# Row statistics of the first block taken from the turned input instead of from loaded rows

**Trace summary.** How to read it: one execution, slowest core, us unless ns; L and a number is a source line. 1 busy time by engine, 2 the same in 40 slices (tenths; PEclk the granted TensorE clock), 3 DMA queues, 4 the chain that set the end, 5 groups by cost and what they waited for, 6 DMA issues and landing times. The chain is left out here.

```text
span 1940.6 us, 21165 instructions; the slowest of 8 cores (1907.2 to 1940.6 us)
## 1 busy us (share of the span) xinstructions
PE 1652.3 (85%) x8369; PEld 1353.4 (70%) x8369; DVE 1038.8 (54%) x1441; ACT 546.8 (28%) x804; POOL 411.0 (21%) x530
## 2 busy tenths in 40 slices
PE   5899999999966887865799569899999666669997
PEld 5788888888855663115688458788888565569996
DVE  4510031222208815996565368689998646745444
ACT  4521101011002212004444245333332233244342
POOL 0111000000004734995000144211111134200000
PEclk9899999999987988987889879999999878889999
DMA  7742111111019975740443444222222194236552
GB/s 238 217 98 71 49 33 44 33 33 33 1 40 206 221 157 150 260 139 2 123 149 112 159 124 131 73 68 83 78 93 89 55 248 120 81 116 217 186 173 98
DMA packets 128523, 223.18 MB, mean 115 GB/s; under 512 B 27636, under 2 KB 73892, under 8 KB 127140
## 3 DMA queue, kind: packets, MB, share of 16 engines
q1 hardware_dynamic: 101608, 154.18, 27.8%
q0 software_dynamic: 15488, 52.96, 8.3%
q10 hardware_dynamic: 11328, 14.68, 3.3%
HBM read 177.25 MB, written 44.54 MB: 114 GB/s over the span
## 5 line engine op out<-in xcount | busy, mean ns | idle before, releaser
L113 PE MATMUL fc_ps<-fc_x_hi,fc_w_hi 128*128 128x512 f32 (+1 forms) x800 | 309.8, 387 | 3.1 <-DVE fc_x_lo L119 3.1
L113 PE MATMUL fc_ps<-fc_x_hi,fc_w_lo 128*128 128x512 f32 (+1 forms) x800 | 309.1, 386 | 0.0
L113 PE MATMUL fc_ps<-fc_x_lo,fc_w_hi 128*128 128x512 f32 (+1 forms) x800 | 309.1, 386 | 0.0
L1930 DVE SCALAR_TENSOR_TENSOR mc_acc<-mc_ps,mc_taps,mc_acc 128x488 f32<-128x488 f32 (+2 forms) x324 | 216.6, 669 | 20.7 <-DVEq L1935 6.0
L113 PE MATMUL mc_ps<-m_h_hi,mc_w_hi 128*128 128x512 f32 (+1 forms) x480 | 175.5, 366 | 7.5 <-DVE mc_w_lo L119 6.1
L113 PEld LDWEIGHTS fc_ps<-fc_x_hi,fc_w_hi 128*128 128x128 f32 x800 | 154.5, 193 | 32.0 <-issue 3.2
L113 PEld LDWEIGHTS fc_ps<-fc_x_lo,fc_w_hi 128*128 128x128 f32 x800 | 154.2, 193 | 29.3
L113 PEld LDWEIGHTS fc_ps<-fc_x_hi,fc_w_lo 128*128 128x128 f32 x800 | 154.2, 193 | 29.4
L113 PE MATMUL mc_ps<-m_h_lo,mc_w_hi 128*128 128x512 f32 (+1 forms) x480 | 174.6, 364 | 0.0
L113 PE MATMUL mc_ps<-m_h_hi,mc_w_lo 128*128 128x512 f32 (+1 forms) x480 | 174.4, 363 | 0.0
L119 DVE TENSOR_TENSOR fc_w_lo<-fc_wt,fc_w_hi 128x1024 fp32r<-128x1024 f32 x24 | 29.2, 1225 | 176.1 <-ACT fc_w_hi L316 176.0
(11 more groups left out here) (396 smaller groups left out, 3421.4 us busy)
## 6 DMA issues: line engine op xcount, KB each, us to landing
y_yt<-in_w_ada_dram SPq DMA_DIRECT2D x12, 2048.0 KB, 9.1
fc_wt<-in_w_mix_dram SPq DMA_DIRECT2D x24, 512.0 KB, 4.9
ff_wg<-in_w_gate_dram SPq DMA_DIRECT2D x22, 512.0 KB, 5.9
ff_wg<-in_w_up_dram SPq DMA_DIRECT2D x22, 512.0 KB, 6.7
ff_wd<-in_w_down_dram SPq DMA_DIRECT2D x22, 512.0 KB, 4.6
st_xc<-s_xbc SPq DMA_DIRECT2D x17, 640.0 KB, 9.2
m_x_rows<-in_w_mix_dram SPq DMA_DIRECT2D x20, 512.0 KB, 3.9
s_xbc<-mc_acc POOLq DMA_DIRECT2D x40, 256.0 KB, 2.3
```

The source lines that it names most:

```text
L113: mm = nc.tensor.matmul(to, left[x], right[y], start=(first and p == 0), stop=(last and p == 2))
L1930: last = nc.vector.scalar_tensor_tensor(out=to[:, :, lo:hi], in0=of[:, :, lo + k - half:hi + k - half], scalar=taps[:, t, k:k + 1], in1=to ...
```

**Starting point.**

| what | value |
|---|---|
| three timed runs, us | 1934.45, 1934.97, 1942.9 (median 1934.97) |
| profiled execution, us; its span on the slowest core | 1942.32; 1940.6 |
| spans of the 8 cores, us | 1907.2 to 1940.6 |
| busy: PE, DVE, ACT, POOL | 85%, 54%, 28%, 21% |
| 20 to 40 us: PE busy, DMA share | 16.90 of 20.00 us, 0.94 |
| 30 to 60 us: PE busy, granted clock, DMA share | 24.98 of 30.00 us, 0.85, 0.71 |
| 60 to 130 us: PE busy, granted clock, DMA share | 70.00 of 70.00 us, 0.91, 0.62 |
| 130 to 200 us | 70.00 of 70.00 us, 0.99, 0.29 |
| 200 to 560 us: PE busy | all of the time |

**Task.**

```python
def rmsnorm(h, gain): ...            # h / sqrt(mean(h*h over the 1024 channels) + eps) * gain

def first_block(x, norm_gain, w_in, ...):      # x: 1 x 2048 x 1024, float32
    h = x
    for l in range(DEPTH):
        xn = rmsnorm(h, norm_gain[l])
        proj = jnp.einsum('bld,dc->blc', xn, w_in[l])      # 24 tiles of 128 columns
        ...                                                 # s5 and short-conv mixers on proj
    return rmsnorm(h, final_norm_gain)
# second_block (a second mixer and a feed-forward block) follows
```

**Change tried.** Each turned piece is squared by ScalarE (128x2048), VectorE adds the eight channel groups (a reduction over k of a strided view), TensorE sums over the partitions by a product with ones, ScalarE takes the root of 256 columns on all partitions, and VectorE inverts it (256 columns) and scales the piece. The rows are not loaded. The order of the loads, of the ScalarE and VectorE work and of TensorE's sums in the program changes with it.

```diff
@@ -169,32 +169,32 @@
         wt = m.sb("wt", P, RAW, KD, P)
         w_hi, w_lo = m.sb_r("w_hi", P, WS, KD, P), m.sb_r("w_lo", P, WS, KD, P)
 
-        place = m.sb("place", P, 2 * KD * PW + 2 * D)
+        place = m.sb("place", P, 3 * KD * PW)
         turned_rows = place[:, 0:2 * KD * PW].rearrange("p (s k l) -> p s k l", s=2, k=KD)
-        rows = place[:, 2 * KD * PW:].rearrange("p (s d) -> p s d", s=2)
+        sq = place[:, 2 * KD * PW:].rearrange("p (k l) -> p k l", k=KD)
         y = place[:, 0:L]
         sz = place[:, L:L + 2 * NB].rearrange("p (s l) -> p s l", s=2)
         v = place[:, L + 2 * NB:2 * L + 2 * NB + 2]
...
-        stat = m.sb("stat", P, 3, TILES)
-        diag = m.sb("diag", P, 2, P)
+        part = m.sb("part", P, PW)
+        root = m.sb("root", P, PW)
+        inverse = m.sb("inverse", P, PW)
...
@@ -212,32 +212,20 @@
                     sp.wait_ge(los, i - RAW + 1)
                 sp.dma_start(wt[:, i % RAW, :, :], d["w_mix"][tile_at[kind] + t, :, :, :]).then_inc(loaded[i % RAW], 16)
 
-            def load_rows(t):
-
-                if t >= 2:
-                    sp.wait_ge(squared, t - 1)
-                sp.dma_start(rows[:, t % 2, :], x_rows[t * P:(t + 1) * P, :]).then_inc(rows_in[t % 2], 16)
-
             def load_turned(q):
 
                 if q >= 2:
                     sp.wait_ge(x_los, q - 1)
                 sp.dma_start(turned_rows[:, q % 2, :, :], x_turned[q, :, :, :]).then_inc(turned_in[q % 2], 16)
 
-            load_rows(0)
-            load_rows(1)
+            load_turned(0)
             sp.dma_start(gain[:, :], columns(d["norm_gain"][0], KD), allow_slow_non_contiguous=True).then_inc(vec, 16)
-            load_turned(0)
             weights(0)
             weights(1)
-            load_rows(2)
-            load_rows(3)
             load_turned(1)
             weights(2)
             weights(3)
             for q in range(2, PIECES):
-                load_rows(2 * q)
-                load_rows(2 * q + 1)
                 load_turned(q)
...
@@ -246,21 +234,19 @@
 
         @block.tensor
         def _(pe):
-            def spread_factors(q):
-
-                pe.wait_ge(diags, 2 * q + 2)
+            def sum_partitions(q):
+
+                pe.wait_ge(summed, q + 1)
                 if q >= 2:
-                    pe.wait_ge(placed, q - 1)
-                for r in range(2):
-                    mm = nc.tensor.matmul(psr[q % 2][:, r * P:(r + 1) * P], ones[:, :], diag[:, r, :], start=True, stop=True)
-                mm.then_inc(spread, 1)
-
-            spread_factors(0)
-            spread_factors(1)
+                    pe.wait_ge(rooted, q - 1)
+                nc.tensor.matmul(psr[q % 2][:, 0:PW], ones[:, :], part[:, :], start=True, stop=True).then_inc(totalled, 1)
+
+            sum_partitions(0)
+            sum_partitions(1)
...
@@ -268,7 +254,7 @@
             for piece in range(PER):
                 for i in range(FIRST):
                     if piece == PER - 1 and i % 2:
-                        spread_factors(PER + i // 2)
+                        sum_partitions(PER + i // 2)
                     pe.wait_ge(los, i + 1)
                     pe.wait_ge(x_los, piece + 1)
                     mm = products(i, i, 0, slice(piece * PW, (piece + 1) * PW))
@@ -278,9 +264,9 @@
                 if n == 0 and i < FIRST:
                     continue
                 if i == 0 and PER * (n + 1) < PIECES:
-                    spread_factors(PER * (n + 1))
-                if i == 1 and PER * (n + 1) < PIECES:
-                    spread_factors(PER * (n + 1) + 1)
+                    sum_partitions(PER * (n + 1))
+                if i == 2 and PER * (n + 1) < PIECES:
+                    sum_partitions(PER * (n + 1) + 1)
                 pe.wait_ge(los, i + 1)
                 if i < FIRST:
                     pe.wait_ge(x_los, PER * (n + 1))
@@ -294,15 +280,19 @@
             act.wait_ge(eps_set, 1)
             nc.scalar.preload_act_table(ACT.Sqrt)
 
+            def squares(q):
+
+                act.wait_ge(turned_in[q % 2], 16 * (q // 2) + 16)
+                if q:
+                    act.wait_ge(summed, q)
+                nc.scalar.activation(sq, turned_rows[:, q % 2, :, :], ACT.Square).then_inc(squared, 1)
+
             def roots(q):
 
-                for t in (2 * q, 2 * q + 1):
-                    act.wait_ge(rows_in[t % 2], 16 * (t // 2) + 16)
-                    nc.scalar.activation(rows[:, t % 2, :], rows[:, t % 2, :], ACT.Square, accum_out=stat[:, 0, t:t + 1])\
-                      .then_inc(squared, 1)
-                act.wait_ge(squared, 2 * q + 2)
-                nc.scalar.activation(stat[:, 1, 2 * q:2 * q + 2], stat[:, 0, 2 * q:2 * q + 2], ACT.Sqrt, scale=1.0 / D, bias=eps[:, :])\
-                  .then_inc(rooted, 1)
+                act.wait_ge(totalled, q + 1)
+                if q:
+                    act.wait_ge(inverted, q)
+                nc.scalar.activation(root[:, :], psr[q % 2][:, 0:PW], ACT.Sqrt, scale=1.0 / D, bias=eps[:, :]).then_inc(rooted, 1)
 
             def round_off(q):
                 act.wait_ge(placed, q + 1)
@@ -343,21 +333,24 @@
                         act.wait_ge(y_made, at - 1)
                     nc.scalar.activation(sz[:, n % 2, :], bank[:, :], ACT.Silu).then_inc(act_freed, 1)
 
+            squares(0)
+            split(0)
             roots(0)
-            split(0)
             split(1)
+            squares(1)
             round_off(0)
             roots(1)
             split(2)
             split(3)
             round_off(1)
-            roots(2)
-            roots(3)
+            squares(2)
+            squares(3)
             for n in range(LB):
                 for q in range(PER * (n + 1), min(PER * (n + 2), PIECES)):
+                    roots(q)
                     round_off(q)
                     if q + 2 < PIECES:
-                        roots(q + 2)
+                        squares(q + 2)
                 for i in range(FIRST):
                     take(n * FIRST + i)
                     if n == LB - 1 and i < WS - 1:
@@ -365,7 +358,6 @@
             nc.scalar.preload_act_table(ACT.Silu)
 
             act.wait_ge(x_los, PIECES)
-            act.wait_ge(squared, TILES)
             for s in range(FIRST * LB, len(units)):
                 i, n = units[s]
                 if n == 0 and i + WS - 1 < len(items):
@@ -381,23 +373,20 @@
                 dve.wait_ge(his, i + 1)
                 minus_hi(nc, w_lo[:, i % WS, :, :], wt[:, i % RAW, :, :], w_hi[:, i % WS, :, :]).then_inc(los, 1)
 
-            def factors(q):
+            def sums(q):
+
+                dve.wait_ge(squared, q + 1)
+                if q:
+                    dve.wait_ge(totalled, q)
+                nc.vector.tensor_reduce(part[:, :], sq.rearrange("p k l -> p l k"), mybir.AxisListType.X, ALU.add).then_inc(summed, 1)
+
+            def norm(q):
                 dve.wait_ge(rooted, q + 1)
-                nc.vector.reciprocal(stat[:, 2, 2 * q:2 * q + 2], stat[:, 1, 2 * q:2 * q + 2]).then_inc(inverted, 1)
+                nc.vector.reciprocal(inverse[:, :], root[:, :]).then_inc(inverted, 1)
                 dve.wait_ge(inverted, q + 1)
-
-                if q:
-                    dve.wait_ge(spread, q)
-                for r in range(2):
-                    nc.vector.tensor_scalar(diag[:, r, :], ident[:, :], stat[:, 2, 2 * q + r:2 * q + r + 1], None, ALU.mult)\
-                      .then_inc(diags, 1)
-
-            def norm(q):
-                dve.wait_ge(spread, q + 1)
-                dve.wait_ge(turned_in[q % 2], 16 * (q // 2) + 16)
                 for k in range(KD):
                     to = turned_rows[:, q % 2, k, :]
-                    last = nc.vector.scalar_tensor_tensor(out=to, in0=to, scalar=gain[:, k:k + 1], in1=psr[q % 2][:, 0:PW],
+                    last = nc.vector.scalar_tensor_tensor(out=to, in0=to, scalar=gain[:, k:k + 1], in1=inverse[:, :],
                                                           op0=ALU.mult, op1=ALU.mult)
                 last.then_inc(placed, 1)
 
@@ -439,18 +428,18 @@
                     dve.wait_ge(act_freed, freed[s])
                     nc.vector.tensor_tensor(yn, yn, sz[:, n % 2, :], ALU.mult).then_inc(y_made, 1)
 
-            factors(0)
+            sums(0)
             dve.wait_ge(vec, 16)
             for q in range(PIECES):
+                if q == 0:
+                    split(0)
                 norm(q)
                 if q < 2:
-                    split(2 * q)
-                    split(2 * q + 1)
-                    rest(q)
+                    for i in range(1 if q == 0 else 2, 2 * q + 2):
+                        split(i)
                 if q + 1 < PIECES:
-                    factors(q + 1)
-                if q >= 2:
-                    rest(q)
+                    sums(q + 1)
+                rest(q)
             for i in range(WS - 1):
                 split(FIRST + i)
             dve.wait_ge(x_los, PIECES)
```

(27 more changed lines are left out.)

**Effect.** Run time went up by 2.1%.

The kernel with the change takes 1.0212 times the time of the kernel before, 95% interval 1.0181 to 1.0243, which is 41 us on 1935; the profiled execution took 1978.51 us with a span of 1976.8 us on its slowest core (core 4, as before). Timed once more beside the kernel before, on another chip, the ratio was 1.0239 (1.0123 to 1.0354).

A forecast was written before the change was run, and what follows sets the result against it. TensorE was taken to bound the first stage; pieces of some 18 us would end its 16 first units at 166 instead of 125 us, some 40 us later, taken as 38 after clock effects: 1973 us, range 1955 to 1987.

The forecast's parts named there:

- the first stage is TensorE's: First stage: TensorE bounds the kernel once fed, busy from 60 to 560 us, so delayed x pieces reach the end one for one.
- less DMA traffic would bring nothing by itself: First stage: 8 MB of row loads go away, but TensorE's last two waits before the change were only 1.97 and 3.05 us.
- the row statistics of the kernel before were ready ahead of the turned piece: Kernel before, first stage: rows had buffers of their own, and their factor was ready before the turned piece was.
- The chain of one piece: First stage, each piece: load 5.6, square 1.9, root 0.4, reciprocal 1.7, scaling 3.2, reduction 2.2, subtraction 2.3; 17.3 us, some 18 with handovers.
- The reduction at the 2.2 us of a subtraction of that size: VectorE, each of eight pieces: adding up 2048 elements was put at 2.2 us, like the subtraction of that size.
- The walk through the program: First stage: second block at 74 us instead of 57, four waits of some 8 us, pieces done at 144 instead of 99.
- a clock less throttled between the waits, and slow restarts after them: TensorE, first stage: the clock takes back some of 40 us, restarts after idle add some; 38 us taken.
- The time: Whole kernel: 1973 us, range 1955 to 1987, 38 us added; slower by over 0.5% given 0.91.
- The other side: First stage: halved traffic brings pieces early, the line hides behind products, two waits of 5 us vanish; 1930 us, no separate chance.

**Why the prediction was right, and which terms were mis-sized.**

The main cause: taking the statistics from the turned piece (256 rows of x with the channels on partitions) puts that piece's load, which may start only when the piece two before it is finished, into the chain of every piece, and ScalarE stands before that load while the root of a piece already loaded waits behind it. In the changed kernel ScalarE waits 54.7 us for turned pieces in the first 170 us. With a third buffer for these pieces and nothing else of the order changed, the kernel was 0.82% slower than the kernel before (1.0059 to 1.0105) instead of 2.1% to 2.4%. With ScalarE's order alone altered, so that the root is taken ahead of that wait, it was 1.2% slower (1944.6 us against 1922.2).

The rest is VectorE's added work, a reduction of 3.66 us and a reciprocal of 1.75 us for each of eight pieces. With the third buffer and a reduction over only two of the eight channel groups (0.69 us) together, the kernel was within its interval of the kernel before (1.0023, 0.9981 to 1.0065). So these two causes account for the loss within what was measured. They are not simply added: the short reduction without the third buffer took 23.8 us of VectorE's work away, and the stage's last product then came 15 to 18 us earlier.

- **That the first stage is TensorE's, and a delay there reaches the end one for one: right in the main.** The stage's last product came 42 to 51 us later on the eight cores, 46.6 on average; their spans grew by 41.7 on average, by 29 to 58 on single cores, and the kernel became 41 us slower. Why the later stages took some 5 us less, no run here explains.
- **That less DMA traffic would bring nothing by itself: right.** The DMA share between 60 and 130 us fell from 0.62 to 0.32, and the kernel became slower; with both causes taken out it was still no faster than before (1.0023).
- **That the row statistics of the kernel before were ready ahead of the turned piece: wrong for three of the eight, without harm to the sum.** On core 4 VectorE waited 1.31, 9.15 and 8.62 us for the spread factor before it scaled three of the pieces (at 24.36, 41.80 and 84.36 us), and for a piece's load only before the first, 2.95 us. The old statistics were no free path; the new chain was longer still.
- **The chain of one piece, 17.3 us with some 18 after handovers: right in sum, by luck in its terms.** A piece took 18.0 us, as forecast. The load was put at 5.6 us; in that piece it took 4.9 from issue to the squares (61.95 to 66.82), and 4.9 to 6.7 in others where ScalarE waited for it. The steps followed each other without the 0.7 us of handovers. These two made up for the reduction. The reciprocal was put at 1.7 from one of 432 columns in 2.86 us, and took 1.75.
- **The reduction at the 2.2 us of a subtraction of that size: mis-sized.** The subtraction took 2.29 us, and the reduction 3.66, 1.5 us more than was put, some 12 us over eight pieces. A run in which it took 3.0 us less for each piece moved the end of the stage by 15 to 18 us, so I estimate the worth of this error at some 8 us. The Trainium skill, in "VectorE: DVE Perf Modes", section "The perf-mode tier table", puts a float32 `tensor_tensor` of 2048 elements at 2293 ns and both it and `tensor_reduce` in the 1x mode; this case's subtraction agrees (2.28 to 2.29 us), but the same mode is not the same time here. The Trainium skill, on the same page under "Rules for kernel authors", calls `tensor_reduce` the slowest operation of VectorE. The trace agrees for this reduction beside the subtraction, and not in general: the reciprocal took 1.75 us for only 256 columns.
- **The walk through the program: its waits were fewer and its starting point off.** The second block of 512 rows was expected at 74 us and came at 80.07. After it four waits of some 8 us were expected; there were three places, with 6.61, 5.18 (3.74 and 1.44) and 7.29 us. The pieces were expected done at 144 us and were done at 153.3. Two of the later ones took 22.7 and 23.5 us instead of 18, as ScalarE copied four results out (3.8 us) ahead of the root, and the last took only 9.2. The first sixteen results were expected at 166 us instead of 125. ScalarE took the last of them at 179.72 instead of 130.36, which is 49 us later and not 41:

```profile
130.36 1.09 ACT L330 ACTIVATE fc_out<-fc_ps 128x512 f32<-128x512 f32 x1 [4.01 <-PE fc_ps L113]
...
179.72 1.10 ACT L320 ACTIVATE fc_out<-fc_ps 128x512 f32<-128x512 f32 x1 [4.25 <-PE fc_ps L113]
```

- **That a clock less throttled between the waits, and slow restarts after them, net to a small gain of 2 us: wrong in sign.** From 80 to 130 us, with products of 512 columns in both kernels, the granted clock was 0.79 after the change and 0.93 before, and a matmul took 0.291 us of busy time instead of 0.233: 7.7 us lost over 131 matmuls. Over the whole stage on core 4 the products took 7.9 us longer, beside 4.8 us of a later first product and 34.8 us more of standing still.
- **The time: close, and in part by luck.** 38 us were forecast (ratio 1.020), 41 measured. The stage itself ended 47.5 us later on core 4, 9.5 more than was forecast; the longer reduction and the lower clock both point that way. This core's later stages took 11 us less than before, which was not forecast and brought the total back near it.
- **The other side, that the chain hides behind the products for want of traffic: did not happen.** It does happen almost wholly once the load is taken out of the chain and the reduction is short (1.0023).

**What to carry to other kernels.**

When a statistic is moved from its own early copy to the buffer that it will scale, ask what that buffer waits for: the load, the statistic and the scaling become one line, and halved traffic gives nothing back where no one waited for it. In an engine's program, put nothing that waits for a future load ahead of work on data already there; putting that right alone took this kernel from 2.1% to 1.2% slower. What was left with a buffer more, 0.8%, was added work that TensorE waits for. If the statistic must be taken from the piece itself, give it a buffer more, and count each added operation where it stands between two pieces, not by its share of the span.

**What the runs showed of the hardware that was not expected.**

- A VectorE reduction in a strided view took 3.66 us for 128x2048 to 128x256 (eight numbers to a sum), against 2.29 us for a subtraction of 128x2048. With two numbers to a sum, 128x512 to 128x256 in the same view, it took 0.69 us, as much as an elementwise product of two 128x512 operands in the same kernel (0.692). So the stride alone does not slow it down with sums of two; whether the length of the sum does, or the stride together with it, wasn't tried. In the kernel before with the reduction and reciprocal added it took 3.9 us on average, up to 4.2 on core 5.
- A reciprocal of 128x256 took 1.75 us, one of 128x2 0.16 us.
- After a stop TensorE runs slower. The two-part product with ones took 1.22 us after waits of 6.87 and 12.39 us, and 0.59 us where TensorE had been at work. After the stop of 12.39 us products of 512 columns start 0.43 us apart up to 84.47 us, and 0.23 apart from 85.10 on. From 60 to 130 us, with the stops, the mean granted clock was 0.73, between the levels of 1.2 and 2.4 GHz. Core 4:

```profile
46.56 0.59 PE L242 MATMUL fc_psr<-fc_part,all_ones 128*128 128x256 f32 x2
...
83.62 0.63 PE L113 MATMUL fc_ps<-fc_x_hi,fc_w_lo 128*128 128x512 f32 x1
84.05 0.63 PE L113 MATMUL fc_ps<-fc_x_hi,fc_w_hi 128*128 128x512 f32 x1
...
86.02 0.39 PE L113 MATMUL fc_ps<-fc_x_lo,fc_w_hi 128*128 128x512 f32 x1
86.24 0.39 PE L113 MATMUL fc_ps<-fc_x_hi,fc_w_lo 128*128 128x512 f32 x1
```
